# Gate chunks of the merge inside the attention stages, turns by transpose, and the order of splits around the norms

## The edit

- The 24 gate chunks (`gm`) come ahead of the branch and output chunks (`br`) in the stream. Eight are multiplied inside the stick-breaking attention, four inside NSA, twelve inside the recurrence, each beside copies to `sg0` and `sg12`; the three sigmoids follow in one instruction for each branch. The low parts of chunks 12 to 23 and of the three behind them are written by GpSimd.
- Branch chunks are filled (12 in place of 16, with 8 output chunks between and behind them), and two of them are taken between two halves of the reciprocal of the recurrence's norm. Its scale and epsilon go into ScalarE's root.
- `transposed` is TensorE's transpose in place of a matmul with the identity.
- In the softmax stages one `tensor_tensor_reduce` for each query half makes the negated score and its minimum, where there were a scalar_tensor_tensor and two reductions.
- Around norms ScalarE's last split stands behind the root, VectorE's late splits behind the residual, and the low parts of the normed tile between its multiplications. The order of `hi` and `hg` in the projection is swapped.

```diff
     def transposed(out, v, unit):
-        return nc.tensor.matmul(out, v, unit, start=True, stop=True)
+        return nc.tensor.transpose(out, v, unit)
...
     def norm_act(act, n, source, base, hb=None, counts="part", first_chunks=0, last=None):
...
+        act.wait_ge(sum_ready, n + 1)
+        nc.scalar.activation(norm_t[:, :], ps[:, 7, 0:T], ACT.Sqrt, ...).then_inc(rms_ready, 1)
         if last is not None:
             walk_act(act, Step(last - 1), 1, 0)
-        act.wait_ge(sum_ready, n + 1)
-        nc.scalar.activation(norm_t[:, :], ps[:, 7, 0:T], ACT.Sqrt, ...).then_inc(rms_ready, 1)
...
         for k in range(KD):
             ins = nc.vector.scalar_tensor_tensor(dst[:, k, :], x[:, k, :], par_(weight, k), rstd[:, :], ...)
             ins.then_inc(h_tile if hb is not None else x_normed, 1)
+            if hb is not None and k % 2 and k >= 3:
+                low((k - 3) // 2)
...
     def split_z(dve, dc, st, name, per, n, last=False):
...
-        if late is not None:
-            walk_dve(dve, st, *late)
-        if st.s >= 1:
+        if st.s >= 1 and not last:
             walk_dve(dve, st, a, b)
...
-            nc.vector.scalar_tensor_tensor(a_s[:, p, :], ps[:, 4 + p, 0:SC3], SCALE, bias(st), ALU.mult, ALU.add).then_inc(s_read, 1)
-            dve.wait_ge(s_read, st.lin(1, base + 1))
-            nc.vector.tensor_reduce(a_max[:, p, 0:1], a_s[:, p, 0:P], AX.X, ALU.max, negate=True)
-            nc.vector.tensor_reduce(a_max[:, p, 1:2], a_s[:, p, P:SC3], AX.X, ALU.max,
-                                    negate=True).then_inc(max_ready, 1)
+            for c, (lo, hi) in enumerate(((0, P), (P, SC3))):
+                ins = nc.vector.tensor_tensor_reduce(a_s[:, p, lo:hi], ps[:, 4 + p, lo:hi], bias(st)[:, lo:hi], -SCALE,
+                                                     3e38, ALU.add, ALU.min, a_max[:, p, c:c + 1])
+            ins.then_inc(s_read, 1)
...
+    def gate_pe(pe, g, lo=0, hi=KD):
+        if lo == 0 and g >= 2:
+            pe.wait_ge(gate_raw, g - 1)
+        r = arrived(pe, Step(g), 1, CH["gm"])
+        for k in range(lo, hi):
+            ins = exact(ps[:, gate_bank(g), 0:T], wt(r, k), (h_hi[:, k, :], h_lo[:, k, :]), k == 0, k == KD - 1)
+        if hi == KD:
+            ins.then_inc(chunk_done, 1)
+
+    def gate_act(act, g):
+        act.wait_ge(chunk_done, CH["gm"] + g + 1)
+        nc.scalar.activation(gate_tile(g), ps[:, gate_bank(g), 0:T], ACT.Copy).then_inc(gate_raw, 1)
+        split_hi(act, Step(g), 1, CH["gm"] + RING)
...
         for j in range(n):                       # stick-breaking attention, TensorE
             scores(j)
-        keep_clock_pe(10, 2)
+            if j % 2:
+                gate_pe(pe, j // 2)
+        gate_pe(pe, 4)
         for j in range(n):
             sums_behind(j)
-        keep_clock_pe(4, 2)
+            if j % 4 == 3:
+                gate_pe(pe, 5 + j // 4)
         for j in range(n):
             values(j)
+            if j == 3:
+                gate_pe(pe, 7)
+
+    def gates_beside_pe(pe, s):                  # NSA: a quarter of a chunk with each head
+        gate_pe(pe, 8 + s // 4, s % 4 * 2, s % 4 * 2 + 2)
...
             ins.then_inc(lv_turned, 1)           # recurrence, each level
-            if lv >= 1:
-                keep_clock_pe(3, 7)
+            if lv == 0:
+                pe.wait_ge(hg_dve_s, 3)
+            gate_pe(pe, 14 + lv, 0, KD // 2)
...
             ins.then_inc(lv_scored, 1)
+            gate_pe(pe, 14 + lv, KD // 2, KD)
...
-        dve.wait_ge(hg_pe_s, 2)
-        dc.link(nc.vector.tensor_scalar(tmp2, ps[:, 6:8, :]..., 1.0 / P, EPS, ALU.mult, ALU.add))
-        nc.vector.reciprocal(tmp2, tmp2).then_inc(hg_dve_s, 1)
-        dve.wait_ge(hg_act_s, 5)
+        dve.wait_ge(hg_act_s, 4)
+        dc.link(nc.vector.reciprocal(h_tmp[:, 0:2, :], h_tmp[:, 0:2, :]))
+        branch_dve(dve, dc, 0)
+        dc.link(nc.vector.reciprocal(h_tmp[:, 2:4, :], h_tmp[:, 2:4, :]))
+        branch_dve(dve, dc, 1)
         dc.link(nc.vector.tensor_tensor(h_o, o_acc, h_tmp, ALU.mult))
...
+        values(0)                                # recurrence, GpSimd
+        values(1)
+        split_lo_pool(pool, CH["gm"] + 12 + RING)
+        for lv in range(len(LEVELS)):
+            if lv + 2 < len(LEVELS):
+                values(lv + 2)
+            split_lo_pool(pool, CH["gm"] + 13 + lv + RING)
+        for c in range(CH["gm"] + 21, CH["br"] + 3):
+            split_lo_pool(pool, c + RING)
...
+        for e, (i, m) in enumerate(BR):          # merge, TensorE
+            if i == 3:
+                pe.wait_ge(z_ready, ZB["merge"] + m + 1)
+                down(pe, arrived(pe, Step(e), 1, CH["br"]), ez[m % 2], m == 0, m == KD - 1)
+                continue
+            b = BRANCHES.index(e)
+            pe.wait_ge(gate_raw, 3 * KD)
+            if b >= 4:
+                pe.wait_ge(branch_taken, b - 3)
+            if i == 2:
+                pe.wait_ge(hg_dve_s, 4)
+            r = arrived(pe, Step(e), 1, CH["br"])
+            up(pe, r, ps[:, branch_bank(e), 0:T], 0, 4, (oT_hi, oT_lo), 4 * i, inc=False)
+            up(pe, r, ps[:, branch_bank(e), T:2 * T], 4, 4, (oT_hi, oT_lo), 4 * i)
...
             residual_dve(dve, dc, 1, CH["qkv"])
+            for c in (3, 2):
+                walk_dve(dve, Step(CH["qkv"] - c), 1, 0)
+            norm_dve(dve, dc, 2, "mix1", HP[2])
             walk_dve(dve, Step(CH["qkv"] - 1), 1, 0)
-            norm_dve(dve, dc, 2, "mix1", HP[2])
```

More of the change, by code:

```diff
@@ L135 @@
 GSCALE = 2.0 ** 14
+BR = ((0, 0), (1, 0), (0, 1), (1, 1), (2, 0), (2, 1), (0, 2), (3, 0), (1, 2), (3, 1), (2, 2), (0, 3), (3, 2), (1, 3),
+      (3, 3), (2, 3), (3, 4), (3, 5), (3, 6), (3, 7))
+BRANCHES = [e for e, (i, _) in enumerate(BR) if i < 3]
 def build(nc, stream, xT, par, con, alibi_t, wg, wcmpk, wcmpv, peT, subk, fin2, y):
@@ L247, in build @@
     alibi = s_.take(8, SC3)
+    h_lf = s_.take(4, T)
+    O_BLK = s_.at
     blk_k, blk_v = s_.take(16, 2, CMP), s_.take(16, 2, 32)
-    h_lf = s_.take(4, T)
-    hq, hf, hi, hg = (hfeat[:, 4 * i:4 * i + 4, :] for i in range(4))
+    sg0, sg12 = at(O_BLK, KD, T), at(A0, 2 * KD, T)
+    part = at(O_ATT + 4 * T, 2, T)
+    hq, hf, hg, hi = (hfeat[:, 4 * i:4 * i + 4, :] for i in range(4))
     g_ = Area(SCR)
@@ L587, in norm_dve, with split_z @@
             return
[L588 to L591, removed]
+        low(3)
         dve.wait_ge(h_part, hb + 4)
-    def split_z(dve, dc, st, name, per, n, late=None):
+    def split_z(dve, dc, st, name, per, n, last=False):
         dve.wait_ge(z_full, st.lin(1, ZB[name] + 1))
@@ L642, in one @@
             nc.vector.tensor_tensor(z_f, silu_o, conv_u, ALU.mult).then_inc(z_full, 1)
-            split_z(dve, dc, st, name, 3, n, late=(a, b) if last else None)
+            split_z(dve, dc, st, name, 3, n, last)
         steps(dve, dc, 0, n - 2, 2, one, first=2, per=5)
@@ L675, in one @@
             nc.vector.tensor_tensor(z_f, conv_g, bank(par, 0), ALU.mult).then_inc(z_full, 1)
-            split_z(dve, dc, st, "sc", 4, KD, late=(a, b) if last else None)
+            split_z(dve, dc, st, "sc", 4, KD, last)
         steps(dve, dc, 0, KD - 1, 6, one)
@@ L841, in head_stages_pe, with heads_pe @@
         return scores, turn, values
-    def heads_pe(pe, base, n, k, v, q=None):
+    def heads_pe(pe, base, n, k, v, q=None, beside=None):
         scores, turn, values = head_stages_pe(pe, base, k, v, q)
@@ L849, in one @@
                 scores(st)
-            if st.s in (1, 2):
-                keep_clock_pe(2, 2)
+            if beside is not None and st.s < n:
+                beside(pe, st.s)
             if 2 <= st.s <= n + 1:
@@ L865, in copy_weights, with soft_act @@
         nc.scalar.activation(a_t[:, st.mod(2), :], ps[:, 6 + st.mod(2), 0:SC3], ACT.Copy).then_inc(et_copied, 1)
-    def soft_act(act, base, n, loop=True):
+    def soft_act(act, base, n, loop=True, beside=None):
         def one(st):
@@ L880, in one @@
                 copy_weights(act, base, prev(st, 2))
+            if beside is not None:
+                beside(act, st.s)
         steps(act, None, 0, n, 2, one, first=2 if loop else n)
@@ L884, in soft_act, with soft_dve @@
         one(Step(n + 1))
-    def soft_dve(dve, dc, base, n, bias, out, loop=True):
+    def soft_dve(dve, dc, base, n, bias, out, loop=True, beside=None):
         def score(st):
@@ L910, in one @@
                 rows(prev(st, 3))
+            if beside is not None:
+                beside(dve, st.s)
         steps(dve, dc, 0, n, 2, one, first=4 if loop else n, per=1)
@@ L973, in stick_act @@
             log(Step(j))
+        gate_act(act, 3)
+        gate_act(act, 4)
         for j in range(n):
             weight(Step(j))
+            if j % 4 == 3:
+                gate_act(act, 5 + j // 4)
+        act.wait_ge(hg_dve_s, 1)
+        nc.scalar.activation(h_k, h_tmp, ACT.Exp).then_inc(hg_act_s, 1)
+        act.wait_ge(hg_act_s, 2)
+        gate_act(act, 7)
     def stick_dve(dve, dc, base, n, out):
@@ L995, in rows @@
```

(128 more changed lines are left out.)

76 lines of the change are left out of this document (53 added, 23 removed).

## What the kernel has to compute

```python
def hybrid_mixer(h, w_in, ...):
    proj = h @ w_in
    sb_q, sb_k, sb_v, nsa_q, nsa_kv, nsa_g, hg_q, hg_f, hg_i, hg_g, merge_g = jnp.split(proj, offsets, axis=-1)
    o_sb = stick_breaking_attention(...)        # 8 heads of 64
    o_nsa = nsa_attention(...)                  # 8 heads, compressed + selected + window
    o_hg = rms_norm(hgrn2_recurrence(...)) * jax.nn.silu(hg_g)   # 4 heads of 128
    gm = jax.nn.sigmoid(merge_g).reshape(B, T, 3, D)
    m = gm[:, :, 0] * (o_sb @ w_sb) + gm[:, :, 1] * (o_nsa @ w_nsa) + gm[:, :, 2] * (o_hg @ w_hg)
    return m @ w_out
```

## The kernel as it stood

| | before |
|---|---|
| median of 3 runs | 1934.39 us (1934.3 to 1934.46) |
| profiled execution: time / span | 1937.23 / 1935.3 us |
| mean granted TensorE clock | 0.983 |
| PE, DVE, ACT, POOL busy | 97%, 71%, 45%, 1% |

### Profiler output for the unedited kernel

How to read it: one execution, slowest core, us unless ns; L and a number is a source line. 1 busy time by engine, 2 the same in 40 slices (tenths; PEclk the granted TensorE clock), 3 DMA queues, 4 the chain that set the end, 5 groups by cost and what they waited for, 6 DMA issues and landing times.

```text
span 1935.3 us, 38995 instructions
## 1 busy us (share of the span) xinstructions
PE 1872.0 (97%) x14078; PEld 1755.2 (91%) x14078; DVE 1375.9 (71%) x2408; ACT 871.7 (45%) x1310; POOL 19.4 (1%) x40
## 2 busy tenths in 40 slices
PE   9999999999999999989889999999999999999998
PEld 8999999988999999978789999999999988887886
DVE  5677887865787844347666659996777778886565
ACT  4343434354434345364344445454444434444554
POOL 0000000010000000000000000000000000000000
PEclk9999999999999999889989999999999999999999
DMA  5546564423455525310046534555554545555554
GB/s 200 185 131 188 176 189 132 162 87 124 159 188 180 176 89 183 120 55 1 1 147 201 175 120 163 166 173 181 165 167 164 176 142 173 172 173 178 188 192 141
DMA packets 80420, 294.29 MB, mean 152 GB/s; under 512 B 8976, under 2 KB 9136, under 8 KB 79968
## 3 DMA queue, kind: packets, MB, share of 16 engines
q1 hardware_dynamic: 79632, 290.03, 45.9%
q0 software_dynamic: 720, 3.32, 0.5%
HBM read 292.26 MB, written 1.05 MB: 152 GB/s over the span
## 4 chain that ended last, share of the span: by engine, by line
PE 83%; DVE 13%; ACT 3%; issue 1%; DMA 0%; SPq 0%; DVEq 0%; ACTq 0%
PE ps L484 18%; PE ps L433 18%; PE ps L435 17%; PE ps L434 17%; DVE m L407 3%; PE ps L439 2%; PE ps L1571 2%; DVE m L1474 1%; PE ps L518 1%; DVE m L1470 1%; DVE m L582 1%; DVE m L1478 1%; PE ps L819 1%; ACT m L395 1%; PE ps L818 1%
## 5 line engine op out<-in xcount | busy, mean ns | idle before, releaser
L433 PE MATMUL ps<-m,m 128*128 128x256 f32 x3312 | 953.1, 288 | 29.6 <-DVE m L407 12.0
L434 PE MATMUL ps<-m,m 128*128 128x256 f32 x3312 | 942.4, 285 | 0.0
L435 PE MATMUL ps<-m,m 128*128 128x256 f32 x3312 | 942.3, 285 | 0.0
L407 DVE TENSOR_TENSOR m<-m,m 128x1024 fp32r<-128x1024 f32 x546 | 663.1, 1222 | 371.9 <-ACT m L395 370.5
L395 ACT ACTIVATE m<-m 128x1024 fp32r<-128x1024 f32 x546 | 573.6, 1051 | 233.5 <-PE ps L435 231.7
L433 PEld LDWEIGHTS ps<-m,m 128*128 128x128 f32 x3312 | 640.5, 193 | 38.8 <-issue 21.4
L434 PEld LDWEIGHTS ps<-m,m 128*128 128x128 f32 x3312 | 640.6, 193 | 0.6 <-issue 0.2
L435 PEld LDWEIGHTS ps<-m,m 128*128 128x128 f32 x3312 | 640.0, 193 | 0.0
L484 PE MATMUL ps<-m,m 128*128 128x512 f32 x1536 | 360.1, 394 | 2.0 <-DVE m L1669 2.0
L484 PEld LDWEIGHTS ps<-m,m 128*128 128x128 f32 x1536 | 287.1, 189 | 61.8 <-issue 2.1
L1630 ACT ACTIVATE m<-m 128x256 fp32r (+1 forms) x128 | 53.4, 418 | 204.0 <-PE ps L484 196.1
(11 more groups left out here) (225 smaller groups left out, 1222.5 us busy)
## 6 DMA issues: line engine op xcount, KB each, us to landing
m<-stream SPq DMA_DIRECT2D x546, 512.0 KB, 3.3
m<-alibi_t POOLq DMA_DIRECT2D x1, 1536.0 KB, 10.5
m<-con SPq DMA_DIRECT2D x1, 1417.0 KB, 10.6
m<-xT SPq DMA_DIRECT2D x1, 1024.0 KB, 4.9
y<-m SPq DMA_DIRECT2D x4, 256.0 KB, 2.6
m<-wcmpk POOLq DMA_DIRECT2D x1, 512.0 KB, 5.2
m<-wcmpv POOLq DMA_DIRECT2D x1, 512.0 KB, 5.6
m<-fin POOLq DMA_DIRECT2D x1, 512.0 KB, 5.3
```

Source lines behind the costliest of these rows:

```text
L407: nc.vector.tensor_tensor(w_lo[:, r, :], raw[:, r, :], w_hi[:, r, :].bitcast(F32), ALU.subtract)\
L433: nc.tensor.matmul(out, lhs[0], rhs[0], start=start, stop=False, **kw)
L434: nc.tensor.matmul(out, lhs[0], rhs[1], start=False, stop=False, **kw)
L435: return nc.tensor.matmul(out, lhs[1], rhs[0], start=False, stop=stop, **kw)
```

## On the chip

Run time went down by 2.2%.

| | before | after |
|---|---|---|
| median | 1934.35 us (4 runs, 1934.15 to 1934.46) | 1891.95 us (4 runs, 1890.83 to 1892.36) |
| ratio | | 0.978, 95% interval 0.9763 to 0.9797 |
| profiled execution: time / span | 1937.23 / 1935.3 us | 1892.17 / 1890.4 us |
| mean granted TensorE clock | 0.983 | 0.986 |

A forecast was written before the change was run, and what follows sets the result against it. TensorE was taken as the bound where the change acts, though not everywhere with useful work. Gains of 33 us (merge stretch), 6 (earlier attention) and 14 (between stages) sum to 53, so 1881; stated 1880 us, range 1858 to 1903.

The forecast's parts named there:

- The stretch of the merge: From 842.5 to 1098.2 us: 24 gate chunks move into attention stages and recurrence, replacing dummies and waits; 33 us saved.
- 8 us of waits: In the merge's stretch: perhaps 8 us of TensorE waits around the recurrence's end, within 230 us afterwards.
- up to 14 us off for the turns: In the merge's stretch: 96 transposes, each taking half of a product with the identity, save up to 14 us more.
- 255.7 us before: The stretch from 842.5 to 1098.2 us before the change, set against 230 us afterwards.
- The turns of the earlier attention: In the earlier attention: cheaper turns give about 6 us.
- The norms: Between stages: late splits and ScalarE's split leave the path; 3.3 us at four boundaries, one more at a fifth, 14 us.
- What the forecast feared: Splits and copies stretch heads and levels, TensorE falls to half clock for 92 us of attention work; about 1945 us.

## Review

### Why the prediction was right in direction and range, and where it missed

**Outcome.** Forecast: 1880 us, 54 us faster, between 1858 and 1903. Measured: 1891.95, 42.4 us faster. The main cause of the gain is that 24 gate chunks of the merge, 71 us of TensorE work in a stretch that was bound by TensorE alone (576 of the 960 matmuls that took 118.4 us), now run inside the attention stages and the recurrence, most of them where TensorE had dummies and waits. With this move made (and the filled branch chunks, the reciprocal in two halves and the low parts on GpSimd that go with it, which no run parts from it), but turns, score instruction and norm order as before, the kernel took 1914.57 us, 20 us less. The stretch from the feature chunks to the last output chunk fell by 26.4 us in that run, and by 35.1 in the whole change. The second cause is the turn as a transpose: with the identity matmul put back, the kernel took 1907.08 us, 15.1 us more.

**The stretch of the merge: forecast 33 us, measured 35.1, in part by luck.** The sum was 130 us of chunks, 92 us of the stages' own work, 8 us of waits, and up to 14 us off for the turns, against 255.7 us before. Three terms were off, and not the same way. The 255.7 us end ahead of the last output chunk, while the 44 chunks of the sum include it: the like span before is 259.4 us. With the identity matmul put back the stretch took 234.2 us, where the sum had 230 without the turns, so the turns gave 9.9 us of the 14: the sum halved 0.86 us for a head's three, which is the length of overlapping records, and up to what follows they took 0.67 us as matmuls and 0.33 as transposes. And the waits were more than 8 us: TensorE's row is 15.4 us short of full between 831.4 and 1055.7 us, 5.0 of it in one wait for the recurrence's normed output. The terms as stated leave 25.7 us without the turns and 39.7 with all of them; 33 was chosen between.

**Not all 24 chunks went where TensorE had room, which the forecast did not price apart.** In the kernel before TensorE was already busy 39.36 of 40.90 us in NSA. With the move alone a NSA head's period went from 2.33 to 3.03 us, and the stage grew by 9.5 us for four chunks that take 11.8 us in the merge. The gain came from the eight chunks in the stick-breaking attention (13.9 us more there for 23.7 us of work) and those in the recurrence, which took the place of waits and of most of the 78 dummies (18.7 us) that are gone from this stretch.

**The turns of the earlier attention: forecast 6 us, measured 6.8.** 5.3 of them go when the matmul is put back. A head's period went from 2.45 to 2.15 us on average. The Trainium skill, "TensorE: Matmul & The Clock Gate", Part 4, gives about 275 ns for a bf16 turn of 128 by 128 in a kernel; by that figure three in a row would be, as an estimate, 0.83 us. The float32 records here last 278 ns on average, so the trace agrees on the record, but three turns in a row take 0.33 us up to what follows, against 0.67 for three matmuls: the records overlap, and one record's length is not what a turn costs.

**The norms: forecast 14 us, measured about 1.3 in the change and 3 alone. This step failed.** The forecast took two late splits (2.27 us) and ScalarE's split ahead of the root (1.04 us) from the chain of waits and subtracted them whole at each boundary between stages. The chain names what ended last; it does not say by how much. At the boundary behind the first FFN the norm's sum on TensorE had ended 0.3 us before the root started, and the last down chunk ran beside the late splits. With both splits gone the sum's 3.6 us end last, and 0.9 us are won up to the root. With this order alone put into the kernel before, it took 1930.97 us, ratio 0.9985 (0.9972 to 0.9997), and the five boundaries between stages, read from the last matmul of one to the 25th of the next, gave 0.91, 1.12, 0.48, -0.51 and 1.13 us.

**Two of the five boundaries got longer in the change itself, which the forecast did not see.** In the change they gave 0.91, 1.13, 0.47, -0.54 and -0.64 us. At the two norms in a row ahead of the mixer (the double norm) the low parts between the multiplications put off the full normed tile that 32 small gate products need; TensorE waited 1.76 us and then took 5.47 us for them. At the merge's end VectorE waits for the last output chunk before the residual starts, where 1.1 us were to be won. With that wait taken out, and the low parts put behind the multiplications again at the double norm, the first gap went from 24.60 to 22.32 us and the reciprocal at the merge's end from 6.04 to 4.28 us behind the last matmul. The whole time of that kernel, 1890.02 us, is too close to the change's to be told apart from it.

**What the forecast feared did not come.** TensorE did not fall to half clock among short pieces: the granted clock was 1.00 from 874 to 986 us, and 0.96 in the stick-breaking stretch ahead, where it had been 0.84. (The 1945 us given for that case does not follow from its terms: 92 us more and half of 53 us kept make about 2000.) The levels did stretch, from 3.98 to between 5.2 and 6.0 us, and GpSimd has a part in it: while it subtracts, VectorE's first addition of a level took 1.88 us against 0.73 before. With the low parts of the levels on VectorE the addition took 0.69 us and the levels stood 5.07 us apart, so the larger part of the stretch stays; the time, 1887.92 us, was not clearly another. The Trainium skill, "SBUF — State Buffer", section "SBUF: two separate sides", says that a VectorE instruction with two SBUF inputs and a GpSimd instruction that reads SBUF share a port pair: whichever starts first holds it for the whole instruction, and the other is blocked. The trace agrees in this: an addition that began at 947.42 us beside a subtraction of 946.43 to 948.82 us ended at 949.36, 0.55 us behind it, as all seven first additions did, while VectorE's product of PSUM and SBUF, begun at 951.63 us beside a subtraction of 951.52 to 953.95, kept its 0.68 us. The same stretching stands in the wait for the recurrence's normed output: two of VectorE's instructions ahead of it, beside subtractions of GpSimd, took 1.90 and 1.22 us where their like without one took 0.69 and 0.47, 2.0 us more in all. No run took these subtractions off GpSimd.

### What to carry to other kernels

Where a tuned kernel has a stage bound by one engine's throughput and another bound by latency, move independent work from the first into the second; price it at the bound engine's pace and count the dummies it replaces. Price each place by itself: where the bound engine is already full, as TensorE was beside NSA's heads, the work is paid for again (9.5 of 11.8 us here). Work that a chain of waits shows is worth only the distance to the next path that ends: before subtracting it, look for the other operand of the same wait and when that was ready. Before work goes to GpSimd, look whether VectorE combines two SBUF tiles on the path at that time: here such additions went from 0.73 to 1.88 us.

### What was not expected of the hardware

GpSimd's 128x1024 subtraction took 2.40 us, VectorE's 1.22, and it stretched an addition of two SBUF tiles from 0.73 to 1.88 us. A float32 turn by transpose is one record where one by a matmul with the identity is two, and three of them cost 0.33 against 0.67 us. At the double norm a wait of 1.76 us, in place of 0.56, went with small products that took 5.47 us in place of 4.39; the granted clock while they ran was 0.66 and 0.84.
